# First gate block of a convolution partly computed among the norm's transposes, vectors loaded earlier, last down matrix in halves

### What is the reference?

```python
def hier_moe(x, ...):            # top 2 of 32 experts for each token
    def expert_block(args):
        xblk, e = args
        hid = jax.nn.silu(xblk @ w_eg[e]) * (xblk @ w_eu[e])
        return hid @ w_ed[e]
    ...                          # weighted sum of each token's two rows

def conformer_conv(h, conv_buf, w_pw1, b_pw1, w_dw, b_dw, ln_g, ln_b, w_pw2, b_pw2, prompt):
    u = h @ w_pw1 + b_pw1
    a, gate = jnp.split(u, 2, axis=-1)
    u = a * jax.nn.sigmoid(gate)
    if prompt:
        ext = jnp.pad(u, ((0, 0), (C_KERNEL - 1, 0), (0, 0)))
    else:
        ext = jnp.concatenate([conv_buf.astype(u.dtype), u], axis=1)
    y = causal_dwconv(ext, w_dw) + b_dw          # 31 taps
    y = jax.nn.silu(layernorm(y, ln_g, ln_b))
    return y @ w_pw2 + b_pw2, ext[:, -(C_KERNEL - 1):]

# layer 0: x = x + hier_moe(rmsnorm(x, ...));  layer 1: x = x + conformer_conv(rmsnorm(x, ...), ...)
```

### What was edited?

- In the last expert of each layer the down matrix comes as two loads, and the product waits for the second only ahead of its second half.
- The vectors (the taps in loads of at most 8 rows) and the samples' old state are loaded behind the first half of `w_pw1` and ahead of the expert rows that are read back; the vectors lie where `prod` will be, and no longer in `y`.
- The norm's transposes use PSUM banks 2, 3, 5 and 6. Once two token tiles are copied, TensorE computes the 16 products of the first block for tokens 0 to 255 in banks 0 and 1: 3 ahead of the third tile's transposes, 4 ahead of the fourth's, 9 behind.
- `glu(0)` computes tokens 256 to 511 alone.

```diff
--- before.py
+++ after.py
@@ -188,9 +188,10 @@
         class Norm:
 
 
-            def __init__(self, n, gain, HT, HN, G, sample_bank, JUNK=None, wait_x=None):
+            def __init__(self, n, gain, HT, HN, G, sample_bank, JUNK=None, wait_x=None, banks=(0, 1, 2, 3)):
                 self.n, self.gain, self.HT, self.HN, self.G, self.sample_bank, self.JUNK, self.wait_x = n, gain, HT, HN, G, sample_bank, JUNK, wait_x
                 self.kept = HN.shape[1]
+                self.banks = banks
 
             def at(self, count, per):
                 return self.n * per + count
@@ -220,7 +221,7 @@
                 for j in range(2):
                     act.wait_ge(n_turned, self.at(2 * t + j + 1, HALVES))
                     nc.scalar.activation(self.HT[:, 4 * j:4 * j + 4, t * 128:(t + 1) * 128],
-                                         P[:, (2 * t + j) % 4, :].rearrange("p (k n) -> p k n", k=4), ACT.Copy).then_inc(n_copied, 1)
+                                         P[:, self.banks[(2 * t + j) % 4], :].rearrange("p (k n) -> p k n", k=4), ACT.Copy).then_inc(n_copied, 1)
 
             def scale(self, dve, t):
                 r = rows(t)
@@ -242,7 +243,7 @@
                     return
                 for j in range(2):
                     for k in range(4):
-                        last = nc.tensor.transpose(P[:, (2 * t + j) % 4, k * 128:(k + 1) * 128],
+                        last = nc.tensor.transpose(P[:, self.banks[(2 * t + j) % 4], k * 128:(k + 1) * 128],
                                                    self.HN[:, t % self.kept, (4 * j + k) * 128:(4 * j + k + 1) * 128], ident)
                     last.then_inc(n_turned, 1)
 
@@ -1487,7 +1488,7 @@
         W2 = view(R, KT * 2 * D, KT, D)
         endc = carve_c(R, KT * 3 * D, y=(CT, TOK), diag=(32, 128), strows=(2, D), prod=(NS_, CT, ROW0))
         assert endc <= 3 * EXP, (endc, 3 * EXP)
-        C["vrows"] = C["y"].rearrange("p a b -> p (a b)")[:, 0:D]
+        C["vrows"] = C["prod"].rearrange("p a b c -> p (a b c)")[:, 0:D]
         C["sig"] = C["strows"]
         C["term"] = C["prod"].rearrange("p a b c -> p (a b c)")[:, 0:3 * NP_].rearrange("p (a n) -> p a n", a=3)
         C["acc"] = C["strows"][:, :, NP_:2 * NP_]
@@ -1508,7 +1509,7 @@
 
         HN1 = view(R, KT * 2 * D, NT, D)
         GAIN = AR[:, 6 * D:7 * D]
-        norm1 = Norm(1, A["norm_mix"][1], C["ht"], HN1, GAIN, 4)
+        norm1 = Norm(1, A["norm_mix"][1], C["ht"], HN1, GAIN, 4, banks=(2, 3, 5, 6))
 
         def comb(t, k):
             at = KT * 2 * D + (NT + k) * D if t == TT else KT * 3 * D + (2 * t + k) * D
@@ -1565,9 +1566,10 @@
                        hid_turned=NE, hidt_made=NE, y_made=NE, pass_done=1, slots_made=2, onehot_made=1, slots_done=1, row_copied=2 * NE,
                        fallen=1, step=2)
 
-            def __init__(self, tag, loaded=None, layers_before=0):
+            def __init__(self, tag, loaded=None, layers_before=0, half_in=None):
 
                 self.PER = dict(self.PER)
+                self.half_in = half_in
                 self.s, self.layers_before = dict(loaded or {}), layers_before
                 for u in range(3):
                     for n in MATS + ("gathered", "scattered"):
@@ -1603,7 +1605,14 @@
                     for c in range(3):
                         step(i * 3 + (4 + c), (1 + c) % 3)
                 step(NE - 1, (NE - 1) % 3)
-                self.load(sp, layer, NE - 1, (NE - 1) % 3, before, True, (2,))
+                if not self.half_in:
+                    self.load(sp, layer, NE - 1, (NE - 1) % 3, before, True, (2,))
+                    return
+                sp.wait_ge(self.s["y_done"], self.at("y_done", NE - 3, before))
+                src = A["w_expert_down"][layer, NE - 1].rearrange("(p h c) f -> p h c f", h=2, p=128)
+                u = (NE - 1) % 3
+                for h in range(2):
+                    sp.dma_start(ring(u)[2][:, h], src[:, h]).then_inc(self.half_in if h else self.s[f"down{u}"], 16)
 
 
             def turn_x(self, pe, e, u, n, before, first=False):
@@ -1639,13 +1648,15 @@
                     last = nc.tensor.transpose(P[:, 1, c * 128:(c + 1) * 128], hk[:, c, :], ident)
                 last.then_inc(self.s["hid_turned"], 1)
 
-            def down(self, pe, e, u, n, before, first=False):
+            def down(self, pe, e, u, n, before, first=False, last_one=False):
 
                 pe.wait_ge(self.s["hidt_made"], self.at("hidt_made", e + 1, before))
                 pe.wait_ge(self.s[f"down{u}"], self.at(f"down{u}", n * 16 + 16, before))
                 if not first:
                     pe.wait_ge(self.s["y_made"], self.at("y_made", e, before))
                 for h in range(2):
+                    if last_one and self.half_in and h:
+                        pe.wait_ge(self.half_in, 16)
                     for c in range(2):
                         for q in range(2):
                             last = nc.tensor.matmul(P[q * CAP:(q + 1) * CAP, 4, :], Q["hidt"][:, c, h, :], ring(u)[2][:, h, c, q * HB:(q + 1) * HB],
@@ -1680,7 +1691,7 @@
                 self.gate_up(pe, e, e % 3, e // 3, before)
                 self.down(pe, e - 1, (e - 1) % 3, (e - 1) // 3, before)
                 self.turn_hid(pe, e, before)
-                self.down(pe, e, e % 3, e // 3, before)
+                self.down(pe, e, e % 3, e // 3, before, last_one=True)
 
             def act(self, act, before):
 
@@ -1821,9 +1832,18 @@
                 V.scalar_tensor_tensor(out=SLOTS[0:CAP, 1, :], in0=base, scalar=SKIP, in1=p6[:, :, 2], op0=ALU.add, op1=ALU.add)
                 V.scalar_tensor_tensor(out=SLOTS[CAP:2 * CAP, 1, :], in0=base, scalar=SKIP + 1.0, in1=p6[:, :, 2], op0=ALU.add, op1=ALU.add).then_inc(self.s["slots_made"], 1)
 
+        def gate_product(c, n, where):
+            g, k = n // KT, n % KT
+            w = W1[:, c // 4, k, g * HB + c % 4 * 128:g * HB + (c % 4 + 1) * 128]
+            return nc.tensor.matmul(P[:, 2 * (c % 2) + g, where], w, C["ht"][:, k, where], start=(k == 0), stop=(k == KT - 1))
+
+        def early_gate(ns):
+            for n in ns:
+                gate_product(0, n, slice(0, 256))
+
         def moe_part(layer, final=False):
             part_begins()
-            main_pass = Pass("main", weight_in, layer)
+            main_pass = Pass("main", weight_in, layer, sem("half_in"))
             more_pass = Pass("more")
             RE = {n: sem(n) for n in "g_arg g_exp w_arg w_exp picks ranks vals_made passes_made combined".split()}
             ffn = (ffn0, ffn1)[layer]
@@ -1859,6 +1879,18 @@
                     sp.wait_ge(main_pass.s["gate_done"], main_pass.at("gate_done", NE - 1, 0))
                     sp.wait_ge(main_pass.s["up_done"], main_pass.at("up_done", NE - 1, 0))
                     load_w1(sp, 0, w1a_in)
+                if not final:
+                    sp.wait_ge(main_pass.s["y_done"], main_pass.at("y_done", NE - 2, 0))
+                    st_conv = A["state_conv"][0]
+                    V_ = C["vrows"]
+                    for at in range(0, CK, 8):
+                        n = min(8, CK - at)
+                        sp.dma_start(V_[at:at + n, :], A["w_dw"][0][at:at + n]).then_inc(vec_in, 16)
+                    for i, n in enumerate(("b_dw", "ln_conv_g", "ln_conv_b")):
+                        sp.dma_start(V_[CK + i:CK + i + 1, :], A[n]).then_inc(vec_in, 16)
+                    sp.dma_start(V_[CK + 3:CK + 5, :], A["b_pw1"][0].rearrange("(a d) -> a d", a=2)).then_inc(vec_in, 16)
+                    for j in range(2):
+                        sp.dma_start(C["strows"][0:4 * ROW0, j, :], st_conv[4 * j:4 * j + 4].rearrange("b k c -> (b k) c")).then_inc(st_in, 16)
                 main_pass.await_scatters(sp, 0)
                 for t in range(NT):
                     for k in range(2):
@@ -1872,15 +1904,6 @@
                     sp.wait_ge(out_sp, stores["sp"])
                     sp.wait_ge(out_pool, stores["pool"])
                 else:
-                    st_conv = A["state_conv"][0]
-                    for j in range(2):
-                        sp.dma_start(C["strows"][0:4 * ROW0, j, :], st_conv[4 * j:4 * j + 4].rearrange("b k c -> (b k) c")).then_inc(st_in, 16)
-                    sp.wait_ge(RE["combined"], 1)
-                    V_ = C["vrows"]
-                    sp.dma_start(V_[0:CK, :], A["w_dw"][0]).then_inc(vec_in, 16)
-                    for i, n in enumerate(("b_dw", "ln_conv_g", "ln_conv_b")):
-                        sp.dma_start(V_[CK + i:CK + i + 1, :], A[n]).then_inc(vec_in, 16)
-                    sp.dma_start(V_[CK + 3:CK + 5, :], A["b_pw1"][0].rearrange("(a d) -> a d", a=2)).then_inc(vec_in, 16)
                     sp.wait_ge(RE["combined"], 2)
                     sp.dma_start(C["b2"], A["b_pw2"].to_broadcast((128, D))).then_inc(st_in, 16)
                     load_w1(sp, 1, w1b_in)
@@ -1924,9 +1947,16 @@
                 main_pass.pe(pe, 0)
                 more(pe, layer, lambda b: more_pass.pe(pe, b))
```

(17 more changed lines are left out.)

### Where does the old version spend its time?

The page is one execution under the profiler, slowest core; times in us unless marked ns, Lnnn a source line. Parts: engine busy times, 40 slices in busy tenths (PEclk is TensorE's granted clock), DMA queues, the critical chain, the costliest instruction groups (busy, mean ns, idle before and its releaser), DMA issues. The chain is left out here.

```text
span 1652.7 us, 20823 instructions
## 1 busy us (share of the span) xinstructions
PE 1364.3 (83%) x7894; PEld 731.7 (44%) x7894; DVE 467.6 (28%) x1001; ACT 337.9 (20%) x728; POOL 316.2 (19%) x413
## 2 busy tenths in 40 slices
PE   7999989958997878778756999894999787888871
PEld 3544555634554444444424444442555444444440
DVE  2066444340111000110117988524111101101015
ACT  3244233121110000000013555431111000000002
POOL 1110020101121111111103888100112111111110
PEclk9999868878999999999986999996999999999996
DMA  9710020469999999999986202306999999999994
GB/s 270 214 50 1 10 41 13 55 252 424 424 424 427 427 427 426 427 425 427 426 329 215 115 0 92 121 27 266 376 425 426 426 427 426 425 426 425 428 411 187
DMA packets 75618, 477.80 MB, mean 289 GB/s; under 512 B 25602, under 2 KB 29730, under 8 KB 50952
## 3 DMA queue, kind: packets, MB, share of 16 engines
q1 hardware_dynamic: 62504, 452.41, 66.6%
q0 software_dynamic: 13056, 24.62, 5.5%
HBM read 467.24 MB, written 28.27 MB: 300 GB/s over the span
## 5 line engine op out<-in xcount | busy, mean ns | idle before, releaser
L1629 PE MATMUL psum<-ring,arena 128*64 128x256 f32 x4096 | 493.0, 393 | 86.5 <-DMA ring<-in_w_expert_up 44.3
L1629 PEld LDWEIGHTS psum<-ring,arena 128*64 128x64 f32 x4096 | 290.0, 135 | 270.6 <-DMA ring<-in_w_expert_up 65.8
L1651 PE MATMUL psum<-ring,arena 128*64 128x512 f32 x1024 | 233.8, 597 | 56.6 <-issue 55.0
L1754 POOL COPY arena<-arena 128x1 int32 (+1 forms) x122 | 23.3, 191 | 781.2 <-DVE arena L1732 629.5
L1651 PEld LDWEIGHTS psum<-ring,arena 128*64 128x64 f32 x1024 | 77.5, 136 | 168.2 <-issue 164.2
L1732 DVE COPY arena<-psum 128x512 f32<-128x512 f32 x64 | 44.3, 692 | 300.4 <-PE psum L1651 300.4
L1723 DVE TENSOR_TENSOR arena<-psum,arena 128x256 f32<-128x256 f32 x64 | 27.2, 424 | 320.8 <-ACT arena L1695 320.8
L2208 PE MATMUL psum<-arena,ring 128*128 128x512 f32 x256 | 116.1, 604 | 1.5 <-PEq L121 1.5
L2168 POOL TENSOR_TENSOR ring<-ring 128x512 f32<-128x512 f32 x82 | 104.4, 1274 | 20.3 <-ACT ring L2368 9.7
L1689 ACT ACTIVATE arena<-psum 128x512 f32<-128x512 f32 x64 | 38.2, 597 | 322.6 <-PE psum L1616 322.6
L2480 DVE SCALAR_TENSOR_TENSOR psum<-arena,psum 128x512 f32<-128x512 f32 x129 | 97.4, 755 | 7.3 <-PE psum L2222 3.1
(11 more groups left out here) (422 smaller groups left out, 1211.9 us busy)
## 6 DMA issues: line engine op xcount, KB each, us to landing
ring<-in_w_expert_gate SPq DMA_DIRECT2D x64, 2048.0 KB, 42.3
ring<-in_w_expert_up SPq DMA_DIRECT2D x64, 2048.0 KB, 42.5
ring<-in_w_expert_down SPq DMA_DIRECT2D x64, 2048.0 KB, 42.6
ring<-in_w_in_mix SPq DMA_DIRECT2D x4, 2048.0 KB, 33.9
ring<-in_w_pw SPq DMA_DIRECT2D x4, 2048.0 KB, 26.5
ring<-y_rows SPq DMA_DIRECT2D x16, 512.0 KB, 7.0
ring<-in_w_out_mix SPq DMA_DIRECT2D x1, 4096.0 KB, 16.6
ring<-in_w_pw SPq DMA_DIRECT2D x1, 4096.0 KB, 13.5
```

The source lines that it names most:

```text
L1629: last = nc.tensor.matmul(P[q * CAP:(q + 1) * CAP, bank, 0:HF].rearrange("s (a b) -> s a b", b=2), Q["xt"][:, c, h, :], w[:, h, c, :].rear ...
L1651: last = nc.tensor.matmul(P[q * CAP:(q + 1) * CAP, 4, :], Q["hidt"][:, c, h, :], ring(u)[2][:, h, c, q * HB:(q + 1) * HB], start=(h == 0 a ...
```

### How fast was the old version?

| what | value |
|---|---|
| median of 3 runs | 1653.24 us (1652.83 to 1654.39) |
| the profiled execution's own time, and its span | 1654.49 us, 1652.7 us |
| busy share of the span: PE, DVE, ACT, POOL | 83%, 28%, 20%, 19% |
| mean DMA rate over the span | 289 GB/s |
| DMA share 853 to 856, 856 to 858, 858 to 860 us | 0.69, 0.48, 0.19 |
| DMA share 862 to 865, 865 to 871 us | 1.01, 0.99 |
| granted TensorE clock 853 to 856, 856 to 858, 858 to 890 us | 1.00, 0.86, 0.50 |
| last product of the last expert ends | 852.7 us |
| 32 instructions of L2208 from 911.79 us, clock 1.0 | 13.89 us |

### Faster or slower?

Run time stayed within half a per cent, up by 0.24%.

The kernel became slower: 1659.81 us median (1655.41 to 1664.66, 20 runs) against 1656.19 us (1649.84 to 1658.61, 20 runs) of the kernel before in the same sessions, ratio 1.0024 with a 95% interval of 1.0014 to 1.0035. That is 4.0 us more (0.0024 x 1656). The profiled execution after took 1655.41 us, the fastest of its 20 runs; its span is 1653.6 us.

The account below looks back on a forecast made before the run. The prediction took a serial chain, not weights, as the bound: 3.7 us off, 2.6 back, about 0.5 lost to early loads, 0.2 gained by halves, in all 0.8 us less: 1652.4 us, range 1649.5 to 1655.0.

Parts of the forecast that it names:

- what the early loads cost: Ahead of the norm: early state and vector loads (1.1 MB) push the read-back expert rows back by about 0.5 us.
- strongest counter-case: Early loads queue ahead of expert rows and slow the last scatter; stages shift 3 us, to 1655.5 us; slower given 0.11.
- The early products move the boundary between the parts back: At the first gate block: 16 early products of 256 columns make it begin near 892, some 2.6 us later.
- Behind the boundary VectorE decides: After the boundary VectorE's sample rows (9.56 us, beside GpSimd's work) hold the chain, no longer TensorE.
- the reduction: VectorE's reduction behind the boundary ends 17.0 us after it instead of 18.0, the last state product no longer waiting.
- the taps: The convolution's taps follow at 18 us behind the boundary instead of 21.7, so 3.7 us come off.
- The halves of the last down matrix: In the last expert: halving the last down matrix brings 0.2 us.
- the prediction's own sum: Up to the taps: 3.7 us off, 2.6 back, about 0.5 for early loads, 0.2 gained; in all 0.8 us less.

### Why was the prediction wrong?

The prediction was 0.8 us less than before (1652.4 us, range 1649.5 to 1655.0); measured were 4.0 us more (ratio 1.0024, 1.0014 to 1.0035), which is 1657.2 us from the 1653.24 that the prediction started from. One term of its sum was too small by more than the whole miss.

**The step that failed: what the early loads cost.** The prediction let the state and vector loads push the read-back of the expert rows back by about 0.5 us, because the DMA share had been 0.48 and 0.19 in the stretch where they would run. From the end of the last expert's product to VectorE's first sum of the rows that were read back, 11.3 us became 17.2: 5.8 us more. With both loads put behind the expert rows again, and all else of the change kept, it was 11.4 us. With the state (960 KB) alone early it was 15.2 us, with the vectors (144 KB) alone early 12.3 us. This is the main cause of the slower kernel, and with both loads put back the kernel took 1.0005 of the time before (0.9989 to 1.0020). It is not the only one: with the loads early and the gate products taken out the time was 1.0004 (0.9991 to 1.0017), so the kernel is slower only with both parts (see "two remedies for one wait" below).

The error was to fill an average. Here are the 2 us windows of the kernel before (busy times of PE, PEld, DVE, ACT, POOL, then granted clock, DMA share and GB/s):

```profile
854.00:856.00 2.00, 0.00 (x0) 0.00 (x0) 0.00 (x0) 0.02 (x1) 0.99 (x1) 1.00 0.54 188
856.00:858.00 2.00, 0.00 (x0) 0.00 (x0) 0.00 (x0) 0.00 (x0) 0.00 (x0) 0.86 0.48 184
858.00:860.00 2.00, 0.00 (x0) 0.00 (x0) 0.00 (x0) 0.00 (x0) 0.00 (x0) 0.50 0.19 71
```

And those after, where everything lies 4.8 us earlier:

```profile
852.00:854.00 2.00, 0.00 (x0) 0.00 (x0) 0.00 (x0) 0.00 (x0) 0.00 (x0) 0.62 0.92 244
854.00:856.00 2.00, 0.00 (x0) 0.00 (x0) 0.00 (x0) 0.00 (x0) 0.00 (x0) 0.50 0.93 265
856.00:858.00 2.00, 0.00 (x0) 0.00 (x0) 0.00 (x0) 0.00 (x0) 0.00 (x0) 0.50 0.33 119
858.00:860.00 2.00, 0.00 (x0) 0.00 (x0) 0.00 (x0) 0.00 (x0) 0.00 (x0) 0.50 0.38 101
```

The half-empty windows were not free: in them the last scatter was landing, and the whole chain waited for it; the first half of `w_pw1` was finishing there too (from 854 to 860 us SyncE's queue moved 0.60 MB, GpSimd's 0.26 MB, and SyncE had issued nothing since 846.63). With the early loads on top, the engines were busy 0.92 of the time at 244 to 265 GB/s for all three together, not at the 424 of the expert matrices. An estimate: even if the early loads had all of 250 GB/s, their 1.1 MB would take 4.5 us. From the scatter's issue to the read-back's issue 5.8 us became 8.8, and from there to the first sum 3.6 became 6.4. Where the scatter got through earlier (6.9 us, in the kernel with early loads and no gate products), the rows waited longer (8.4 us), and the sum of the two was about the same, 15.3 against 15.2 us. With the state alone early nearly all of the delay was the scatter's (9.0 and 4.2 us). The Trainium skill, page "DMA: Bandwidth & Descriptors", section "Queues, rings and completion order", says that each DMA engine consumes the descriptors of one queue's ring in order and takes turns between the queues. By that rule the read-back waits behind the state on SyncE's queue while the scatter, on GpSimd's, shares the engines with it. The trace agrees in its times (6.4 for 3.6 us, and 8.8 for 5.8 us). That the early loads cause the delay is shown by putting them back; that it comes about in this way is argued, since no view shows which engine held which load.

**The other side had been named, and priced too low.** The prediction gave as its strongest counter-case that the early loads slow the last scatter and stand ahead of the expert rows, at 3 us and 1655.5 us, just above its own range. The mechanism was this one; the stretch lost 5.8 us.

**The steps that held.** The early products move the boundary between the parts back. The direction held and the size was too large: 2.6 us were forecast, and 26.5 against 25.1 us behind the first sum are 1.4 us. Behind the boundary VectorE decides: the reduction was forecast to end 17.0 us after it and ended at 17.0; the taps were forecast at 18 us and came at 17.8, against 21.7 before. So 3.9 us came off there, with 3.7 forecast. The halves of the last down matrix brought about 0.3 us, with 0.2 forecast (last two down products 4.56 us apart instead of 4.89). With the measured sizes the prediction's own sum is 5.8 + 1.4 - 3.9 - 0.3, so 3.0 us more instead of 0.8 less.

**What the sum did not show: two remedies for one wait.** Before the change TensorE waited 3.6 us for the vectors. The gate products fill that wait and the early vectors remove it; together they gain it once. With the vectors early and no gate products the boundary came 20.4 us behind the first sum; with the products it came at 26.5, 6.0 us later, of which 1.0 us came back behind it. Without early loads the same products gained 2.6 us up to the convolution's first taps (55.6 against 58.2 us from the last product). Each part of the change, the products alone or the loads alone, left the time where it was (1.0005 and 1.0004, intervals of about 0.15% on either side), and the two together lost 0.24%. With only the vectors early, and neither the state nor the gate products, the kernel took 0.9982 of the time before (0.9966 to 0.9997), about 3 us less.

**A loss further on.** GpSimd adds the bias to the last three token tiles before it may start on the taps' sums, and it begins when VectorE has normed the samples, 13 us behind the boundary. Its bias additions ended at 909.4 before and 911.9 after, although the taps began 1.4 us earlier after. From the first taps to the last block's took 0.7 us more than before. That GpSimd's later start makes these 0.7 us was not tested.

**What stays open.** Up to the first taps the early loads alone gained 1.6 us and the gate products alone 2.6 us on the kernel before, and their times don't show it. Both profiles have a short fall of the granted clock late in the convolution, which may be chance; single profiles can't say. The state's bytes slow the last scatter, but why the engines moved so few bytes while busy was not separated: the amount, the 4 KB rows and the other transfers came together. Whether the gate products would do better in fewer pieces, or with the vectors turned ahead of them, was not tried.

### What carries over to other kernels?

A stretch where the DMA engines are half idle may hold the one transfer that everything waits for; before a load is moved there, ask what is landing, on which queue it stands, and at what rate such a load has run, and put it behind the transfer that ends the chain. Two parts of a change that attack the same wait must be priced together: the wait is gained once, and what the second part adds (here 16 products ahead of a barrier) is then all cost. Run the parts alone before keeping the whole.

### What did the runs show of the hardware?

- While the samples' old state (2 x 480 KB, 120 partitions, rows of 4 KB) was loaded beside the end of the `w_pw1` load and the last scatter, the DMA engines were 0.92 busy at only 244 to 265 GB/s; expert matrices ran at about 424 GB/s at a share of 1.0. With the state alone early it was the same: 1.01 and 0.90 busy at 263 and 234 GB/s.
- Two sums over 8 partitions took VectorE 9.57 us together, the first 1.26 us and the second 8.27 us, where sums over 128 partitions took 1.3 us each. GpSimd worked on SBUF from 893.26 to 900.42, and VectorE's second sum ended about 1 us after that:

```profile
893.26 2.55 POOL L2168 TENSOR_TENSOR ring<-keep,arena 128x128 f32<-128x128 f32 x7
...
895.78 4.64 POOL L2173 TENSOR_TENSOR x<-x,ring 128x1024 f32<-128x1024 f32 x2
```

  The Trainium skill, page "SBUF — State Buffer", section "SBUF: two separate sides", says that a VectorE instruction with two SBUF inputs and a GpSimd instruction that reads SBUF exclude each other for a whole instruction. The trace agrees with it (9.55 to 9.57 us in all seven profiles), and VectorE's second sum got no turn between GpSimd's nine instructions either.
- The same wait of TensorE behind the boundary (3.80 us after, 3.79 us with the state loads put back) was followed by eight instructions in 1.90 us at a granted clock of 1.0 in one profile, and in 3.63 us at 0.5 to 0.54 in the other. The clock around a short wait can't be forecast from one trace.
